# Retention's output gate moved from GpSimd to VectorE, with its gates loaded one slot earlier

### What is the reference?

```python
def retention_branch(q, k, v, log_gamma, s0_f, s0_b):
    ...
    o = o_f + o_b[:, ::-1]
    mu = jnp.mean(o, axis=-1, keepdims=True)
    var = jnp.mean(jnp.square(o - mu), axis=-1, keepdims=True)
    o = (o - mu) * lax.rsqrt(var + EPS)
    return o, jnp.stack([s_f, s_b], axis=1)

def finish(x, outs, gates, w_out, g_post, gate_mod):
    mixed = jnp.concatenate([(o.astype(x.dtype) * jax.nn.silu(g)).reshape(bsz, slen, GROUP_W)
                             for o, g in zip(outs, gates)], axis=-1)
    return x + gate_mod * rmsnorm(mixed @ w_out, g_post)
```

### What does the change do?

The multiplication by the gate goes from GpSimd to VectorE, right behind the scaling of the same tile. The load of the gates of tile j is issued in slot j + 18 and no longer in slot j + 19. GpSimd keeps the store. The load of `wo_sb` stays in slot 36.

```diff
                     sp.dma_start(wo_sb[:, :, :], w_out[l].rearrange("(k p) n -> p k n", p=P)).then_inc(wo_in, 16)
-                if 0 <= m - FORE - 1 < NT:
-                    load_ret_gate(m - FORE - 1)
+                if 0 <= m - FORE < NT:
+                    load_ret_gate(m - FORE)
...
-            def gate_ret(j):
+            def store_ret(j):
                 u, b = l * NT + j, j % 2
-                pool.wait_ge(ret.scaled, u + 1)
-                pool.wait_ge(ret.gate_in[b], 16 * (l * NP + j // 2 + 1))
-                nc.gpsimd.tensor_tensor(ret.out_t[:, b], ret.out_t[:, b], ret.raw[:, b, 3 * GW:4 * GW], ALU.mult
-                                        ).then_inc(ret.out_ready, 1)
                 pool.wait_ge(ret.out_ready, u + 1)
                 pool.dma_start(mixed[tok(j), 2 * GW:3 * GW], ret.out_t[:, b]).then_inc(ret.stored[b], 16)
...
-                if 0 <= m - FORE - 2 < NT:
-                    gate_ret(m - FORE - 2)
+                if 0 <= m - FORE - 1 < NT:
+                    store_ret(m - FORE - 1)
...
                 nc.vector.tensor_tensor(heads_of(ret.out_t[:, b]), heads_of(ret.o_c[:, b]),
                                         ret.st[:, b, 3].unsqueeze(2).broadcast_to([P, HEADS, HD]), ALU.mult).then_inc(ret.scaled, 1)
+                dve.wait_ge(ret.scaled, u + 1)
+                dve.wait_ge(ret.gate_in[b], 16 * (l * NP + j // 2 + 1))
+                nc.vector.tensor_tensor(ret.out_t[:, b], ret.out_t[:, b], ret.raw[:, b, 3 * GW:4 * GW], ALU.mult
+                                        ).then_inc(ret.out_ready, 1)
```

### What did one profiled run look like?

One profiled execution on the slowest core, in us unless ns is written; L12 is line 12 of the kernel. 1 busy time (PEld: TensorE's weight loads), 2 busy tenths in 40 slices (PEclk: granted clock), 3 DMA queues, 4 the chain that ended last, 5 costly groups with the idle time before them and its releaser, 6 DMA issues.

```text
span 3600.4 us, 71122 instructions
## 1 busy us (share of the span) xinstructions
PE 3485.3 (97%) x27042; PEld 2527.2 (70%) x27042; DVE 2644.9 (73%) x5591; ACT 1375.5 (38%) x3761; POOL 527.7 (15%) x798
## 2 busy tenths in 40 slices
PE   7999999999999998999999999999999999989998
PEld 6887888888864566555578878887887445565554
DVE  4666678547975687999955766884598557879996
ACT  3422333334443332444453133333344333334443
POOL 0110000100010365000000000001000105620000
PEclk9999999999999997999999999999999999979999
DMA  7443121322233434233432132214323234333332
GB/s 254 148 161 111 61 80 55 112 85 84 77 109 121 130 115 171 90 106 119 143 123 77 70 102 67 74 49 129 95 72 112 95 114 134 131 137 107 106 112 85
DMA packets 248305, 389.39 MB, mean 108 GB/s; under 512 B 30592, under 2 KB 176224, under 8 KB 247840
## 3 DMA queue, kind: packets, MB, share of 16 engines
q1 hardware_dynamic: 178560, 230.04, 20.4%
q0 software_dynamic: 39968, 122.30, 9.0%
q10 hardware_dynamic: 29440, 32.51, 2.9%
HBM read 264.42 MB, written 122.25 MB: 107 GB/s over the span
## 4 chain that ended last, share of the span: by engine, by line
PE 92%; DVE 4%; DMA 1%; issue 1%; ACT 1%; POOL 0%; DVEq 0%; ACTq 0%; POOLq 0%
PE ps L1290 35%; PE ps L1709 14%; PE ps L1338 13%; PE ps L1481 5%; PE ps L1463 4%; PE ps L1450 3%; PE ps L1454 2%; PE ps L1662 2%; PE ps L1616 2%; PE ps L1516 1%; PE ps L1410 1%; PE ps L1687 1%; PE ps L1265 1%; PE ps L1350 1%; PE ps L1587 1%
## 5 line engine op out<-in xcount | busy, mean ns | idle before, releaser
L1290 PE MATMUL ps<-w_sb,s_t 128*128 128x256 f32 x3456 | 825.5, 382 | 7.4 <-DVE s_t L2405 3.7
L1290 PEld LDWEIGHTS ps<-w_sb,s_t 128*128 128x128 f32 x3456 | 627.5, 190 | 95.0 <-issue 13.0
L1290 PE MATMUL ps<-w_sb,hT 128*128 128x256 f32 x2592 | 637.7, 385 | 5.5 <-DVE row_t L2383 2.5
L1709 PE MATMUL ps<-wo_sb,mT 128*128 128x512 f32 x1152 | 537.5, 606 | 2.6 <-ACT mT L2129 2.6
L1338 PE MATMUL ps<-w_sb,hT 128*128 128x512 f32 x1152 | 530.5, 602 | 0.5 <-DVE row_t L2483 0.5
L1290 PEld LDWEIGHTS ps<-w_sb,hT 128*128 128x128 f32 x2592 | 475.3, 192 | 76.0 <-issue 11.8
L2383 DVE TENSOR_TENSOR row_t<-ps,p_t 128x256 f32<-128x256 f32 x324 | 136.9, 422 | 348.4 <-PE ps L1290 348.2
L1338 PEld LDWEIGHTS ps<-w_sb,hT 128*128 128x128 f32 x1152 | 208.0, 191 | 212.1 <-issue 207.5
L1709 PEld LDWEIGHTS ps<-wo_sb,mT 128*128 128x128 f32 x1152 | 206.9, 191 | 208.1 <-issue 197.9
L1087 POOL DMA_DIRECT2D projected<-row_t x216 | 117.8, 545 | 1439.6 <-DVE row_t L2468 866.0
L1888 ACT ACTIVATE p_t<-ps 128x256 f32<-128x256 f32 x324 | 124.4, 384 | 532.2 <-PE ps L1290 529.7
(11 more groups left out here) (265 smaller groups left out, 5827.6 us busy)
## 6 DMA issues: line engine op xcount, KB each, us to landing
projected<-row_t POOLq DMA_DIRECT2D x288, 256.0 KB, 2.5
w_sb<-in_w_in ACTq DMA_DIRECT2D x40, 512.0 KB, 5.2
hg_core<-projected SPq DMA_DIRECT2D x72, 256.0 KB, 4.4
out_streams<-y_t POOLq DMA_DIRECT2D x36, 512.0 KB, 4.9
wa<-in_w_ada SPq DMA_DIRECT2D x10, 1536.0 KB, 8.2
hg_braw<-projected SPq DMA_DIRECT2D x108, 128.0 KB, 2.5
hg_core<-projected SPq DMA_DIRECT2D x36, 384.0 KB, 3.3
mx_t<-mixed SPq DMA_DIRECT2D x36, 384.0 KB, 5.6
```

The costliest lines, as they stand in the source:

```text
L1290: mm = nc.tensor.matmul(ps[:, (u.run + k) % 2, 0:HB], x[:, c], w_blk[:, at[w], c * HB:(c + 1) * HB], start=opens and c == 0, stop=(c == KH ...
L1709: mm = nc.tensor.matmul(ps[:, 6 + g, :], mT[:, t % 2, k, :], wo_sb[:, k, g * GRP:(g + 1) * GRP], start=(k == 0), stop=(k == KC - 1))
```

### What were the times without the change?

| what | value |
|---|---|
| median time of 3 runs | 3599.76 us (3599.41 to 3599.87) |
| profiled execution: its time, its span | 3602.52 us, 3600.4 us |
| busy share of the span: PE, DVE, ACT, POOL | 97%, 73%, 38%, 15% |
| mean granted TensorE clock | 0.98 |
| layer 0, 1250 to 1300 us: PE, DVE, POOL busy; clock | 50.00, 35.95, 27.49 us of 50; 1.00 |
| 1350 to 1400 us | 42.85, 42.09, 31.57 us; 0.89 |
| 1400 to 1450 us (the last slots and the start of HGRN2) | 37.16, 36.32, 17.52 us; 0.60 |
| 1450 to 1500 us | 50.00, 44.53, 3.13 us; 0.99 |
| the gate on GpSimd (L1196), 36 of them | 725 ns median |
| the scaling on VectorE (L2829), same shape, 36 of them | 416 ns median |

### What happened to the run time?

About level: a run takes 0.19% more time than it did.

The changed kernel took 3609.88 us (median of 9 runs, 3606.59 to 3614.07) against 3600.69 us before, timed beside it (9 runs, 3599.41 to 3610.77). The ratio is 1.0019, with a 95% interval of 1.0010 to 1.0028: slower by some 7 us by the ratio (the two medians are 9.2 us apart). Timed a second time, it gave 3611.68 us and a ratio of 1.0024 (1.0015 to 1.0033).

What follows compares the result with a forecast made beforehand. TensorE was taken to bound most of the stage; 0 to 2 us gained per layer, less 0.4 us where the gate lies on VectorE's chain, gave 3598.5 us, between 3589.5 and 3604 us.

Steps and rivals of the forecast that it cites:

- a VectorE operation more, and a GpSimd one less, cost nothing: Where TensorE is full, at 1250 to 1300 us and again from 1450 us, the gate's move costs 0 us.
- The gain that was given back: About 1379 to 1445 us: HGRN2 starts some 5 us sooner, most given back; 0 to 2 us gained per layer.
- The way to a slower time that was named: Stage end: HGRN2 keys come later still, holding TensorE past 1445 us in both layers; about 3605 us, chance 0.07.

### Why was the prediction wrong?

The forecast was 3598.5 us, no change or a small gain; the kernel became slower by 0.19% and, timed again, by 0.24%, that is 7 to 9 us. The main cause that the runs show, though not the whole, is that GpSimd, rid of its gate, starts its next work about 1 us earlier and there holds up a VectorE operation that TensorE waits for: 2.3 to 2.4 us in all, in both traced executions. The gain at the end of the stage that was to outweigh any loss came to nothing on average, because the output weights left later. Where the rest of the 7 to 9 us comes from is not settled.

**The step that failed: "a VectorE operation more, and a GpSimd one less, cost nothing" where TensorE is full.** GpSimd without its gate (0.72 us and 0.30 us of waiting) starts its next work, the rotation of a later tile's queries and keys, about 1 us earlier: in a slot of layer 0 near 1276 us, 2.22 us behind the operation ahead of the gate instead of 3.26 us. There it meets another VectorE operation: a scaling of 128x4 numbers whose mean time went from 729 to 1485 ns, in that slot from 0.17 to 2.83 us. The one that it met before had slack; this one stands ahead of the centring, the square and the turned queries, and TensorE, which had been busy without a gap, now waited. From the first retention output to the last projection matmul the stage took 143.9 to 144.0 us instead of 142.7 to 142.8 us, in both layers, in two executions of the change and in the two variants of it that moved only a load (the weights later, or the gates back to their old slot). With one unused multiplication put back on GpSimd at the old gate's place it took 142.8 us in both layers, with VectorE's gate still there. With the same multiplication and the weights late it took 142.7 us in layer 0 but 144.0 us in layer 1, so the remedy held in three of four layers. What the profile before could have told: the two engines met there already. A pair of 128x256 operations took 2.58 us beside the rotation and 0.75 us at 1417.68 us, and the small scaling itself had instances of up to 2.92 us.

**The gain that was given back: right in kind, too small in size.** VectorE was to start HGRN2 some 5 us sooner; it did, by 4.67 us. The output weights were to leave 4.5 us later, because the last gate load ahead of them waits for tile 15's gated output; they left 5.25 us later. The HGRN2 keys of tile 2, queued behind them, were to land near 1439 us; TensorE got them at 1440.70 us, and at 1442.01 us in the second execution. From there to the first HGRN2 products it took 5.2 and 5.4 us, where the forecast had left 4 us. So the products began at 1445.92 and 1447.39 us instead of the 1443 us of the forecast. Where 0 to 2 us per layer were to be gained, the stretch from the last forward output to the first turned HGRN2 output took 36.6 and 34.7 us in one execution and 39.3 and 37.2 us in the other (36.6 and 37.0 us before): nothing on the average of the four. With the weights issued behind the keys it took 35.2 and 34.8 us, and the kernel was level with the one before (ratio 0.9999, 0.9990 to 1.0008). But the same move took 0.11% (0.02 to 0.19%) off the kernel before as well, so only some 0.1% of what it gained on the change is owed to weights that the change had held up.

**The way to a slower time that was named** was keys so late that they held TensorE past 1445 us in both layers, for 3605 us; it was given a chance of 0.07, although the forecast of 1443 us for the products left only 2 us of room. In layer 0 the products came that late. In layer 1 TensorE waited for the keys too (6.8 and 6.2 us), but the output projection began no later behind the last forward output than before (26.2 and 26.5 us, 26.4 us before). So this way is not the whole of the loss.

**How the 7 to 9 us add up.** In the traced execution of the change that lay near its median, the span was 9.9 us above that of before. Of these 2.4 us are in the slots with projection, 2.9 us between the last forward output and the first turned HGRN2 output, and 2.7 us in the backward pass of layer 1 (140.6 against 137.9 us from its first to its last product of keys and values, which began at 2850.6 us in the kernel before), whose code the change does not touch. The other 1.9 us are spread. In the other traced execution, the fastest of its nine, the span was 4.4 us above: 2.3 us in the slots with projection and 2.8 us in that backward pass, with 2.3 us gained between the last forward output and the turned HGRN2 output. The 2.7 us of the backward pass match one long instance of one VectorE operation there, a product with the decays, which TensorE waited for in both executions of the change. The kernel before with only the weights moved had one as long, and took 142.2 us for the pass (lines of the change and of that kernel, 2840 to 3000 us: minimum, median and longest in ns, then the first and last start):

```profile
L2748 DVE TENSOR_TENSOR ret_bkd<-ret_out_t,ret_dec x18: 424/424/3157, 2847.8 to 2992.6; 128x256 f32<-128x256 f32 x18
```

```profile
L2753 DVE TENSOR_TENSOR ret_bkd<-ret_out_t,ret_dec x18: 424/425/3162, 2846.8 to 2993.5; 128x256 f32<-128x256 f32 x18
```

In the traced execution of the kernel before none was longer than 426 ns. GpSimd was rotating beside the long ones, but as one came without the change too, it is not shown that the change brings them. Either remedy alone, the added GpSimd multiplication or the late weights, brought the kernel to the level of before; both together gave 1.0006 (0.9998 to 1.0015). The level result of the added GpSimd operation (0.9999, 0.9990 to 1.0008) is not the slots with projection alone, which make 2.2 us of it: in its trace the output projection also began at a granted clock of 1.00 in both layers, where it was 0.50 and 0.58 before. With intervals of 0.09% on either side, how the loss is divided between the causes stays open. The upper end of the range, 3604 us, lay 4.2 us above the median of the first three runs of the kernel before, which were within 0.5 us; later runs of that kernel lay between 3598.07 and 3610.77 us.

### What carries over to other kernels?

Taking an operation off an engine that isn't the bottleneck moves everything behind it on that engine earlier: look in the trace for what it will then run beside, and whether that stands on the chain; a long instance of an otherwise short operation is the sign. A load that is moved ahead of a large one must not itself wait for something late, or it holds the large one and all that is queued behind it. Before an expected gain is booked, follow the next engine's program order to the wait that comes after the one that is removed.

### What did the runs show of the hardware that was not expected?

A small VectorE operation can be stretched far beyond its size beside GpSimd: 128x4 numbers took 0.17 us in one slot of the kernel before and 2.83 us in the same slot of the change, while the centring out of PSUM, beside the same rotation, kept its 0.42 us. The Trainium skill says in SBUF — State Buffer, Who interferes with whom, that VectorE and GpSimd share one pair of ports as an exclusive lock, and that where they contend, the one that issues first holds it for the whole instruction and the other fully blocks. The traces agree that one blocks, but not plainly on the order: by its record the stretched operation began at 1275.91 us, while GpSimd was issuing its stores and 0.83 us ahead of the rotation, and it ended 0.71 us behind the rotation's first instruction. In the slots with projection it is the timing of the two engines against each other, not the amount of work, that made the 1.1 to 1.3 us per layer: an added GpSimd operation took them away again in three of the four layers traced with it.

The 4 MB load, once issued, took 14.8 to 18.2 us wherever it was put, and what was issued behind it in the same queue landed behind it: the keys waited on the chain for 15.31 us behind the weights in the change, and with the weights issued behind them TensorE's longest wait for them was 0.3 us.

The clock gave back some of the late start in the first trace of the change: the first six records of the output projection took 4.47 us in the change and 5.42 us before. In both, the granted clock rose from 0.50 (1.2 GHz) to 1.00 (2.4 GHz) while TensorE was turning the keys and what follows them, at about 1440.5 us before and 1443.8 us in the change. TensorE then stood idle again, for 2.61 us before and 1.41 us in the change, and worked on; the clock fell back to 0.50, before at about 1443.9 us, ahead of the output projection, in the change at about 1447.2 us, just behind its start. It rose again at about 1450.8 and 1450.6 us. With the unused GpSimd operation TensorE stood idle there for 0.99 us, the clock rose within that time and was 1.00 from 1446.0 us on, and the first six records took 2.77 us.
